# Four token blocks through the u product in slabs, half a gate in split form, and a reordered tail

## The edit

Blocks 0 to 3 go through u together: their tokens lie in four slabs, each of which holds two slices of the contraction for all four blocks. For each slice TensorE runs the four products of the high parts first, then those with the low part of x, then those with the low part of the weights, and waits for each part on its own. The first half of slab 0 comes in one transfer with the column constants, the first half of the first u weights from ScalarE's queue. There are 22 warm-up products instead of 16. All eight gc units run before the powers and the block sums. h and the first half of the r_conv weights are split as well, and the outputs of the scan's chunks move to later places. In the tail some low splits move behind other work.

```diff
-    WARM_UP, IN_WAIT = 16, 3
+    WARM_UP, IN_WAIT = 22, 3
...
-    units = [("x", 0), ("wu", 0), ("x", 1)] + [("wu", i) for i in range(1, KD // 2)]
-    units += [("x", b) for b in range(2, NPRIOR + 1)]
+    units = [(name, i) for i in range(KD // 2) for name in ("xs", "wu")]
+    units += [("x", b) for b in range(SLAB_BLOCKS, NPRIOR + 1)]
...
-    PIECES = [(("x", 0), 0), (("wu", 0), 0), (("wu", 0), 1), (("x", 1), 0), (("wu", 1), 0), (("wu", 1), 1),
-              (("x", 0), 1), (("x", 1), 1), (("wu", 2), 0), (("wu", 2), 1), (("wu", 3), 0), (("wu", 3), 1)]
-    PIECES += [(u, None) for u in UNITS if u[0] == "x" and u not in HALVED]
+    last_unit.update({("u", b): used_index["xs", KD // 2 - 1] for b in range(SLAB_BLOCKS)})
+    PIECES = [((name, i), j) for i in range(KD // 2) for j in range(2) for name in ("xs", "wu")]
+    PIECES += [(u, None) for u in UNITS if u[0] == "x"]
+    PIECES += [(u, None) for u in EARLY_SPLIT]
...
+        hx_hi = at("hx_hi", 80, [P, KD, NT], f32r)
+        hx_lo = at("hx_lo", 84, [P, KD, NT], f32r)
+        early_hi = ring_hi[0:3] + [at("early_hi", 168, [P, 1024], f32r)]
+        early_lo = ring_lo[0:3] + [at("early_lo", 172, [P, 1024], f32r)]
...
+            sp.dma_start(first_tile[:], first_in).then_inc(columns_loaded, 16)
...
-            act.dma_start(cols_in[:], columns).then_inc(columns_loaded, 16)
+            act.dma_start(slot(("wu", 0))[:, half_cols(0)],
+                          w_units[weight_index["wu", 0]][:, half_cols(0)]).then_inc(first_wu, 16)
...
+            act.wait_ge(hx_ready, 1)
+            wait_used(act, ("x", NPRIOR))
+            S.activation(hx_hi[:], hx[:, :, HALO:TX], ACT.Copy).then_inc(hx_hi_done, 1)
             for b in range(8):
                 powers_out(b)
             for b in range(8):
                 v_out(b)
+                if b % 2:
+                    hi_upto((EARLY_SPLIT[b // 2], None))
...
-            run(step_size(), splits(2))
+            run(step_size(), splits(("wu", KD // 2 - 1)))
             run(magnitude(), itertools.islice(turn_steps, 16))
-            lo_x(3)
+            lo_x(4)
             run(turn_steps, block_norms(0))
             dve.wait_ge(ident_ready, 2)
             run(own_diagonal(), itertools.islice(mag_steps, 5), itertools.islice(table_steps, 13))
-            lo_x(4)
+            lo_x(5)
             run(itertools.islice(table_steps, 4), mag_steps)
-            lo_x(5)
+            lo_x(6)
+            run(itertools.islice(table_steps, 2))
             run(own_hidden())
-            run(itertools.islice(table_steps, 2))
-            lo_x(6)
-            run(itertools.islice(table_steps, 6))
             lo_x(7)
-            run(itertools.islice(table_steps, 2))
-            run(table_steps, block_norms(1))
+            run(itertools.islice(table_steps, 4))
+            run(itertools.islice(table_steps, 4), block_norms(1))
+            run(table_steps)
...
+            dve.wait_ge(hx_hi_done, 1)
+            V.tensor_tensor(hx_lo[:], hx[:, :, HALO:TX], hx_hi[:].bitcast(f32), ALU.subtract).then_inc(hx_split, 1)
             c_blocks()
+            lo_tail(*EARLY_SPLIT[-1])
...
-            lo_tail("so", 1, 1)
+            lo_tail("wo", 0, 0)
             merged_lo(0)
-            lo_tail("wo", 0, 0)
             merge_conv(1)
             lo_tail("wo", 1, 0)
             merge_ssm(1)
-            lo_tail("wo", 0, 1)
+            lo_tail("wo", 1, 1)
             merged_lo(1)
-            lo_tail("gate", 0, 1)
+            lo_tail("ple", 1, 0)
...
+            lo_tail("gate", 0, 0)
...
-            lo_tail("gate", 0, 2)
+            lo_tail("gate", 0, 1)
...
-            def u_first(blocks):
-
+            def u_slabs():
+
+                blocks = range(SLAB_BLOCKS)
                 o = [opened(("u", b)) for b in blocks]
                 for k in range(KD):
-                    ks = slice(k * P, (k + 1) * P)
+                    x_piece, w_piece = (("xs", k // 2), k % 2), (("wu", k // 2), k % 2)
+                    x_hi, x_lo = (w[:, piece_cols(x_piece)].rearrange("p (b t) -> p b t", t=NT)
+                                  for w in hi_lo(x_piece[0]))
+                    pe.wait_ge(hi_done, piece_count[w_piece])
                     for b in blocks:
-                        if k % 4 == 0:
-                            pe.wait_ge(lo_done, piece_count[("x", b), k // 4])
-                        pe.wait_ge(lo_done, piece_count[("wu", k // 2), k % 2])
-                        x_hi, x_lo = hi_lo(("x", b))
-                        last = three(o[b], x_hi[:, ks], x_lo[:, ks], wu_hi[:, k, :], wu_lo[:, k, :], k == 0, k == KD - 1)
-                        if k == KD - 1:
-                            last.then_inc(unit_used, 1)
+                        M.matmul(o[b], x_hi[:, b, :], wu_hi[:, k, :], start=(k == 0), stop=False)
+                    pe.wait_ge(lo_done, piece_count[x_piece])
+                    for b in blocks:
+                        M.matmul(o[b], x_lo[:, b, :], wu_hi[:, k, :], start=False, stop=False)
+                    pe.wait_ge(lo_done, piece_count[w_piece])
+                    for b in blocks:
+                        last = M.matmul(o[b], x_hi[:, b, :], wu_lo[:, k, :], start=False, stop=(k == KD - 1))
+                    if k % 2:
+                        last.then_inc(unit_used, 1)
...
-            u_first((0, 1))
-            u_block(2)
-            u_block(3)
-            o = opened(("own_norm", 0))
-            pe.wait_ge(diag_ready, 1)
-            M.matmul(o[:, 0:TX], ones[:], norm_diag[:], start=True, stop=True).then_inc(side_done, 1)
-            for b in range(4, NPRIOR + 1):
+            u_slabs()
+            for b in range(SLAB_BLOCKS, NPRIOR + 1):
                 u_block(b)
+                if b == NPRIOR - 1:
+                    o = opened(("own_norm", 0))
+                    pe.wait_ge(diag_ready, 1)
+                    M.matmul(o[:, 0:TX], ones[:], norm_diag[:], start=True, stop=True).then_inc(side_done, 1)
 
             pe.wait_ge(hx_ready, 1)
             channel_units("gc", 0, 4)
             pe.wait_ge(u_ready, 1)
             transposes(("u_t", 0), lambda i: u_own[:, i * P:(i + 1) * P])
-            channel_units("gc", 4, 5)
+            channel_units("gc", 4, 8)
             pe.wait_ge(pw_ready, 1)
             for b in range(8):
                 powers(b)
             pe.wait_ge(u_ready, NPRIOR + 1)
             for b in range(8):
                 earlier(b)
-            channel_units("gc", 5, 8)
             channel_units("gs", 0, KS)
...
-            native_rows("rc", {})
-            native_rows("rs", {(0, 0): first_outputs, (1, 0): lambda: outputs(1)})
-            channel_units("bc", 0, KD, {2: lambda: outputs(2)})
+            pe.wait_ge(hx_split, 1)
+            o = opened(("rc", 0))
+            for u in EARLY_SPLIT:
+                natural_unit(u, o, hx_hi, hx_lo, KD)
+            native_rows("rc", (1,), {})
+            native_rows("rs", (0, 1), {(1, 0): first_outputs})
+            channel_units("bc", 0, KD, {0: lambda: outputs(1), 6: lambda: outputs(2)})
```

More of the change, by code:

```diff
@@ L18 @@
 HALF = 512
+SLAB_BLOCKS = 4
 EPS = 1e-6
@@ L54 @@
 UNITS = unit_list()
-WEIGHT_UNITS = [u for u in UNITS if u[0] != "x"]
+WEIGHT_UNITS = [u for u in UNITS if u[0] not in ("x", "xs")]
 COLUMNS = 4 * KD + 2 * KS + 3 * PAIRS
 TAIL = ("co", "so", "wo", "ple", "gate")
-SPLIT = ("x", "wu") + TAIL
-HALVED = (("x", 0), ("x", 1))
+SPLIT = ("x", "xs", "wu") + TAIL
 NATURAL = ("rc", "rs") + TAIL
+EARLY_SPLIT = natural("rc", 0, D)
 def job_of(u):
@@ L74, in job_of, with build_block @@
     return (name, i)
-def build_block(nc, x_blocks, x_rows, x_ext, x_nat, p_t, w_units, columns, b_blk, b_pack, c_pack, post_norm,
+def build_block(nc, first_in, x_slabs, x_blocks, x_rows, x_ext, x_nat, p_t, w_units, b_blk, b_pack, c_pack, post_norm,
                 ple_norm, out):
@@ L154, in build_block @@
         mag = small[:, MAG_COLUMN, :]
-        cols_in = at("cols_in", 122.875, [P, COLUMNS])
+        first_tile = at("first_tile", 204.5, [P, HALF + COLUMNS])
+        cols_in = first_tile[:, HALF:HALF + COLUMNS]
         gain_d = cols_in[:, 0:KD]
@@ L254, in build_block @@
         columns_loaded = sem("columns_loaded")
-        first_half = [sem(f"first_half{i}") for i in range(len(HALVED))]
+        first_wu = sem("first_wu")
         b_loaded = sem("b_loaded")
@@ L284, in build_block @@
         sig_ready = sem("sig_ready")
+        hx_hi_done = sem("hx_hi_done")
+        hx_split = sem("hx_split")
         y_read = sem("y_read")
@@ L314, in ring_slot @@
         def ring_slot(u):
-            return u[1] % RING if u[0] == "x" else tail_units.index(u) % TAIL_RING
+            return u[1] % RING if u[0] in ("x", "xs") else tail_units.index(u) % TAIL_RING
         def piece_cols(piece):
@@ L325, in hi_lo @@
                 return flat(wu_hi[:, cols, :]), flat(wu_lo[:, cols, :])
+            if u in EARLY_SPLIT:
+                return early_hi[u[2]][:], early_lo[u[2]][:]
```

(71 more changed lines are left out.)

## The computation

```python
h = rms_norm(x, pre_norm)
u_ssm, g_ssm, xc, bc, cc, g_conv, r_ssm, r_conv = split(h @ w_in)
y = s5_ssm(u_ssm, ...)            # a diagonal complex scan over all tokens
y = gelu(y); y = y * sigmoid(y @ w_glu + b_glu) * silu(g_ssm)
y_a = y @ w_ssm_out
z = bc * causal_dwconv(cc * xc, conv_w) * silu(g_conv)
y_b = z @ w_conv_out
o = (sigmoid(r_ssm) * y_a + sigmoid(r_conv) * y_b) @ w_o
x = x + rms_norm(o, post_norm)
e = (p @ w_ple) * sigmoid(x @ w_ple_gate)
x = x + rms_norm(e, ple_norm)
```

## Baseline

| what | value |
|---|---|
| time, median of 3 runs | 231.51 us (230.97 to 231.73) |
| the profiled execution, its own time | 230.51 us |
| its span on the slowest core | 228.7 us |
| TensorE, VectorE, ScalarE busy | 209.7 us (92%), 187.6 us (82%), 86.2 us (38%) |
| chain that ended last, by engine | TensorE 70%, VectorE 20%, DMA 4% |
| high split of 128x1024 on ScalarE (L480) | 1.009 us mean, 40 times |
| low split of 128x1024 on VectorE (L675) | 1.166 us mean, 40 times |
| TensorE's waits over 0.7 us | 4.5, 2.4, 1.7, 1.1, 1.0, 0.8 us |

### Profiler output for the unedited kernel

One profiled execution on the slowest core, in us unless ns is written; L12 is line 12 of the kernel. 1 busy time (PEld: TensorE's weight loads), 2 busy tenths in 40 slices (PEclk: granted clock), 3 DMA queues, 4 the chain that ended last, 5 costly groups with the idle time before them and its releaser, 6 DMA issues.

```text
span 228.7 us, 3744 instructions; the slowest of 8 cores (226.2 to 228.7 us)
## 1 busy us (share of the span) xinstructions
PE 209.7 (92%) x1422; PEld 175.5 (77%) x1422; DVE 187.6 (82%) x446; ACT 86.2 (38%) x134; POOL 1.8 (1%) x8
## 2 busy tenths in 40 slices
PE   8289999999999999999899999999999998985970
PEld 8168888888999999543446999999998886865860
DVE  0378989999995199999999998265899977999945
ACT  2367542740189510211010100104449664984330
POOL 1000000001000000000000000000000000000000
PEclk9958999999999999999999999999999999999998
DMA  5999499499999999999688989999999999960002
GB/s 78 258 334 317 107 280 329 132 248 307 279 307 351 380 308 261 302 261 287 234 236 265 272 271 298 295 340 258 355 325 342 334 333 309 327 241 0 1 0 92
DMA packets 16866, 58.63 MB, mean 256 GB/s; under 512 B 2000, under 2 KB 2128, under 8 KB 16848
## 3 DMA queue, kind: packets, MB, share of 16 engines
q1 hardware_dynamic: 16704, 58.34, 81.9%
q10 hardware_dynamic: 144, 0.05, 0.4%
HBM read 57.86 MB, written 0.52 MB: 255 GB/s over the span
## 4 chain that ended last, share of the span: by engine, by line
PE 70%; DVE 20%; DMA 4%; issue 2%; ACT 1%; SPq 0%; DVEq 0%; ACTq 0%
PE banks L1258 24%; PE banks L1230 11%; PE banks L1232 11%; PE banks L1231 11%; PE banks L1270 5%; DMA raw<-in_x_blocks 4%; DVE ring_lo L675 4%; DVE tree L675 4%; PE banks L1339 3%; DVE rot L675 2%; PE banks L1323 2%; DVE rot L1007 1%; PE banks L1314 1%; DVE tree L927 1%; DVE v_all L675 1%
## 5 line engine op out<-in xcount | busy, mean ns | idle before, releaser
L1258 PEld LDWEIGHTS banks<-hx,raw 128*128 128x128 f32 x576 | 65.0, 191 | 1.1 <-issue 0.9
L1258 PE MATMUL banks<-hx,raw 128*128 128x128 f32 (+1 forms) x576 | 65.7, 275 | 0.0
L675 DVE TENSOR_TENSOR ring_lo<-raw,ring_hi 128x1024 fp32r<-128x1024 f32 (+1 forms) x40 | 45.4, 1166 | 6.4 <-ACT ring_hi L480 6.0
L480 ACT ACTIVATE ring_hi<-raw 128x1024 fp32r<-128x1024 f32 (+1 forms) x40 | 38.7, 1009 | 17.5 <-DMA raw<-in_x_blocks 9.1
L1230 PE MATMUL banks<-wu_hi,ring_hi 128*128 128x512 f32 x64 | 26.2, 410 | 5.1 <-DVE wu_lo L681 4.5
L1270 PE MATMUL banks<-raw,hx 128*128 128x512 f32 x64 | 28.3, 597 | 0.0
L1232 PE MATMUL banks<-wu_hi,ring_lo 128*128 128x512 f32 x64 | 26.1, 408 | 0.0
L1231 PE MATMUL banks<-wu_lo,ring_hi 128*128 128x512 f32 x64 | 26.0, 407 | 0.0
L1270 PEld LDWEIGHTS banks<-raw,hx 128*128 128x128 f32 x64 | 11.9, 190 | 14.3 <-issue 14.1
L1230 PEld LDWEIGHTS banks<-wu_hi,ring_hi 128*128 128x128 f32 x64 | 12.7, 198 | 8.6 <-issue 4.7
L527 ACT ACTIVATE gelu_part<-gelu_part 128x128 f32<-128x128 f32 x4 | 1.2, 310 | 39.0 <-DVE gelu_part L1058 39.0
(11 more groups left out here) (177 smaller groups left out, 324.3 us busy)
## 6 DMA issues: line engine op xcount, KB each, us to landing
raw<-in_w_units SPq DMA_DIRECT2D x88, 512.0 KB, 9.0
rows_x<-in_x_rows SPq DMA_DIRECT2D x8, 512.0 KB, 7.8
raw<-in_x_blocks SPq DMA_DIRECT2D x6, 512.0 KB, 12.0
raw<-in_x_blocks SPq DMA_DIRECT2D x4, 256.0 KB, 10.4
hx<-in_x_ext SPq DMA_DIRECT2D x1, 520.0 KB, 9.5
b_c<-in_b_blk SPq DMA_DIRECT2D x1, 512.0 KB, 12.4
post_row<-in_post_norm SPq DMA_DIRECT2D x1, 512.0 KB, 7.4
ple_row<-in_ple_norm SPq DMA_DIRECT2D x1, 512.0 KB, 8.6
```

The source lines that it names most:

```text
L480: S.activation(hi[:, cols], slot(u)[:, cols], ACT.Copy).then_inc(hi_done, 1)
L675: return V.tensor_tensor(o, a, b, op)
L1258: last = M.matmul(o[:, cols], w[:, at_k:at_k + P], moving(k), start=(k == 0), stop=(k == k_count - 1))
```

## Expected

TensorE, busy 92% of the span, was taken to set the time: 231.5 less 2.0 up to the last outputs and 1.8 in the tail gives 227.7. With VectorE's delay a worst case, 227.2 us was taken, range 223.5 to 230.3.

## Timing with the edit

The edit hardly moved the run time (+0.45%).

The changed kernel took 232.52 us (median of 20 runs) against 231.46 us before (20 runs beside them): a ratio of 1.0045, 95% interval 1.0025 to 1.0066, so it is slower by about 1 us: under 1%, but clear of the noise. The forecast was 227.2 us, between 223.5 and 230.3.

A forecast was written before the change was run, and what follows sets the result against it.

The forecast's parts named there:

- The gain of the start: TensorE's start: first product near 9 us instead of 11.1, the clock stays up, u ends about 5.8 us earlier.
- u ends about 5.8 us earlier: End of the u product on TensorE: an earlier first product and a clock that stays up bring it 5.8 us forward.
- Its own two terms: TensorE's start: first product near 9 us instead of 11.1, and about 3.4 us that the granted clock of 0.53 costs.
- The middle: Gate and block sums: split products save TensorE 1.6 us; gc units (5.5 us) and splits (4.4 us) delay VectorE's chain.
- The splits' delay: ScalarE's four splits of 1.0 us between v copies and a 1.2 us low part delay VectorE's chain 4.4 us.
- The 1.6 us saved on TensorE: Half of a gate: 24 split products take 5.5 us instead of 7.13 in fp32, so 1.6 us go.
- The last state: VectorE's last scan state: ready at 144.2 us instead of 140.1, after which the last outputs can start.
- the forecast's worst case: Clock still falls at the start, u ends only 2 us earlier, state at 148.0, tail nothing: 233.4 us; chance of slower 0.08.
- The tail: Normalisation of o: three fewer of nine splits stand before it, one returns in its middle; about 1.8 us earlier.

## Looking back

### Why the prediction was wrong

- **The main cause.** The gain of the start was given back before u was done (u is the first large product, made block by block for eight blocks of 128 tokens). The change put the norm product of the own block behind u block 6 on TensorE, and on VectorE the scaling of h, which needs that product, in front of the low split of block 7 (the pass that makes the low part of its tokens). So VectorE stood still for 4.55 us, TensorE waited 2.87 us for a split that waited for a product of TensorE's own, and then it ran 6.08 us at a granted clock of 0.50. With this one product moved back behind block 4 the changed kernel took 227.58 us instead of 232.52, a ratio to the kernel before of 0.982 instead of 1.0045. With the split alone put ahead of the scaling, so that TensorE's wait went but VectorE's stayed, the spans of the six cores that can be compared fell by about 3 us. Put alone into the kernel before, a like order made it 3.9% slower (240.71 us); there VectorE stood still for 8.88 us and more, so that this run shows the direction and not the size.
- **The step that failed: "u ends about 5.8 us earlier".** The start itself came out better than forecast: the first product came at 7.77 us instead of 11.11, where near 9 was forecast, and the clock stayed up until block 6 was done. With the norm product behind block 4, u ended at 52.78 us on the slowest core, 5.9 us earlier than the 58.71 of before (4.7 us in the mean of the eight cores). In the changed kernel it ended at 58.43. The forecast carried the gain of the first 20 us to the end of u without following the waits in between, though the moved product and the new order of VectorE's steps were both in the diff. Its own two terms, about 2.1 us of earlier start and 3.4 us of clock, make 5.5 us and not 5.8.
- **The middle: the mechanism was right, one size was off.** The forecast said that the gc units in front (products for g_conv that now run ahead of the sums over the earlier token blocks) and the splits between the v copies (ScalarE's copies of these block sums) would delay VectorE's chain and turn most of TensorE's gain into waits. They did: TensorE waited 2.04 us before the first outputs and 1.78 us before the next scan inputs. The splits' delay was put at 4.4 us, though the terms that it names, four splits of 1.0 us and one of 1.2, make 5.2. VectorE's first step on the block sums, the tree, started 3.62 us after the sums ended with the splits and 0.69 us without, so the delay was 2.9 us. The 1.6 us saved on TensorE was right (5.58 us for the split half of the r_conv gate instead of 7.13 in plain fp32), and the trade is a loss: with that half in plain fp32 again the kernel took 229.46 us, and 224.29 us instead of 227.58 with the norm product moved as well, so the splits cost about 3.2 us in both settings.
- **The last state.** VectorE's last state was forecast for 144.2 us on the strength of the early end of u, and came at 147.6. The forecast's own sum, with what was measured, closes: 140.1 us before, plus 4.8 for the gc units (the sums ended 24.6 us after u instead of 19.8; 5.5 were forecast), plus 2.9 for the splits, less 0.3 for u (58.71 - 58.43; 5.8 were forecast), is 147.5. With the norm product behind block 4 the last outputs started at 143.27 us, close to the forecast. The loss through the last state is the one that the forecast's worst case described, where u ends late and the state comes at 148.0; its cause was the order in u, not the clock at the start.
- **The tail: 1.8 us were forecast; the slowest core got nothing, the others some.** From the last outputs to the end the slowest core took 231.5 - 148.33 = 83.2 us, against 228.7 - 146.09 = 82.6 before; in the mean of the eight cores it was 81.7 against 83.1. The normalisation of o did start sooner after the output projection. From the first ple product to the transposes of x1 (x behind the first normalisation) it went from 207.39 - 201.48 = 5.9 us to 210.15 - 204.76 = 5.4, because one split of 1.23 us now lies inside it. The slowest core alone waits 0.45 and 0.83 us for low parts of the conv and SSM paths (no core waited for either before). What ate the rest there was not isolated. With the norm product behind block 4, seven of the eight cores show the second of these waits (0.2 to 0.8 us), and the tail took 82.3 us in the mean. So that kernel's 227.58 us is near the forecast's 227.2 partly by luck: its last outputs came sooner than forecast, and its tail gained less.
- **The gc units.** With three of them put back behind the block sums and all else as changed, the kernel took 230.24 us; so their move cost some 2 us in this setting. In the old place TensorE then waited 1.0 to 3.8 us for the powers of the recurrence, which VectorE made too late for it.
- **The clock.** In these rows the half clock stands behind waits of TensorE: 0.53 behind the first wait of 4.55 us in the kernel before, 0.50 behind the 2.87 us here, and 1.00 in the same stretch where the wait was gone. This agrees with the Trainium skill, "TensorE: Matmul & The Clock Gate", section "What's actually happening", by which activity releases a throttle, between these two levels. Not every such wait was followed by it (see the last section).

### What to carry to other kernels

Where two engines feed each other, follow a moved instruction on both: a product put later on one engine and its reader put earlier on the other can make them wait for each other in turn, and the price is the wait, the clock behind it and everything that the waiting engine had yet to do. Time won at the start counts only once it is followed through each wait up to the stage that consumes it. Work taken from a busy engine by giving more to the engine whose chain ends last can be a loss even where the first gets faster: 1.6 us of TensorE were bought here with 2.9 us at the head of VectorE's chain.

### What was not expected of the hardware

The half clock came behind a rather short wait: after 39 us of products with hardly a gap, 2.87 us of waiting were followed by 6.08 us at 0.50 on core 1, which cost half of that by estimate, about as much as the wait itself. The cores differ: all eight waited 2.86 or 2.87 us there, and in the stretch from 50 to 60 us the granted clock was 0.70 on core 1, 0.83 to 0.90 on six others and 1.00 on core 5. In the kernel before with this order alone, core 3 waited 2.86 us and ran the next 6.38 us at 1.00; a later wait of 3.63 us was followed by 6.38 us at 0.53. Behind the waits of 2.04 and 1.78 us at the first outputs of the changed kernel it was 0.83 for 6.28 us, and the twelve records that then took 6.44 us took 5.42 us in the kernel without those waits.
